# A hybrid decoder layer on 8 cores: the recurrent-branch tiles computed in fp32 on the two column sides of the array

### Which function is being tuned?

```python
h = rms_norm(x, attn_norm)                 # x: 512 tokens x 2048, float32
proj = h @ w_in                            # columns q|k|v (3x1024), z, a, b, xb (1024), yb (1024), two gates (2x2048)
q, k, v = split(silu(causal_conv4(qkv)))
o_gdn = rms_norm(gated_delta_rule(l2(q), l2(k), v, g, beta)) * silu(z)       # needs every earlier token of k, v
xc = causal_conv4(xb) + conv_b
r = sigmoid(blockdiag(xc, w_gate_a) + b_a); i = sigmoid(blockdiag(xc, w_gate_x) + b_x)
o_lru = associative_scan(a(r), b(r, i, xc)) * gelu(yb)                       # needs every earlier token of xb
merged = sigmoid(gate_gdn) * (o_gdn @ w_branch_gdn) + sigmoid(gate_lru) * (o_lru @ w_branch_lru)
x = x + merged @ w_out
x = x + square(relu(rms_norm(x, mlp_norm) @ w_up)) @ w_down
return rms_norm(x, final_norm)
```

### Which lines change?

- The x tiles take neither fp32r nor the split. Each block is multiplied in fp32 by two matmuls with a stationary side of 128x64, one on each 64-column side of the array, straight from the raw weights (`whole`).
- After the last v tile, VectorE adds `act_hi` and `act_lo` into one fp32 tensor `act_f` in 16 additions (job `join`). It lies on the room of `act_hi`; 8 slots (`w_joined`) lie on that of `act_lo`.
- 12 slots open there: these 8 and the 4 on the room of `w_hi` and `w_lo`. At the last two x tiles 8 open instead of 16. The whole number stays 34.
- An own tile g4 stands alone between v7 and x0; the g tiles move by one segment.
- From unit 5 on, the delta-rule matmuls of 128x128 are done as two of 128x64 on the two sides.
- The planned schedule counts 1.5 for two blocks of an x tile where it counted 1.3.

```diff
-EARLY, MORE, LATE = 2, 16, 2 * SPLIT
+EARLY, MORE, JOINED, LATE = 2, 8, 8, 2 * SPLIT
-DIRECT = "qyzgldouw"
+DIRECT = "qyzgldouwx"
@@ SEGMENTS
     ("v7", "q1"),
-    ("x0 x1", "g4 g5"),
-    ("x2 x3", "g6 g7-"),
-    ("x4 x5", "-g7 g0"),
+    ("", "g4"),
+    ("x0 x1", "g5 g6-"),
+    ("x2 x3", "-g6 g7"),
+    ("x4 x5", "g0"),
     ("x6 x7", "g1-"),
     ("", "-g1 g2 g3 l0 l1 l2 l3"),
@@
+SIDES_FROM = 5
-WIDE_TICK, OWN_TICK = 1.3, 0.45
+WIDE_TICK, X_TICK, OWN_TICK = 1.3, 1.5, 0.45
+        if (kind, index) == ("v", HEADS - 1):
+            put("join", m, end, [0.6 * k for k in range(KT)])
@@
-FIRST_AHEAD = (LAST_USE[0] + RAW + EARLY + GROUP - 1) // GROUP * GROUP
+FIRST_AHEAD = (SPLITS[-1] + RAW + EARLY + GROUP - 1) // GROUP * GROUP
+FREED_BY_X, FREED_BY_JOIN = -1, SPLITS[-1] + 8.5
-    opens += [LAST_USE[slot * GROUP // WIDE_K] for slot in range(MORE // GROUP)]
+    opens += [LAST_USE[slot] for slot in range(MORE // GROUP)] + [FREED_BY_JOIN] * (JOINED // GROUP)
     opens += [SPLITS[-1]] * (LATE // GROUP)
@@
-            act = sb("act", [P, KT, 2, T], F32R, before_merge)
-            act_hi, act_lo = act[:, :, 0, :], act[:, :, 1, :]
+            with ExitStack() as acts:
+                act_hi, act_lo = sb("act_hi", [P, KT, T], F32R, acts), sb("act_lo", [P, KT, T], F32R, acts)
+            act_f = sb("act_f", [P, KT, T], where=before_merge)
+            w_joined = sb("w_joined", [P, JOINED, PIECE], where=before_merge)
@@ in the loads
+                if freed_by == FREED_BY_JOIN:
+                    sp.wait_ge(act_joined, KT)
+                    return
@@ TensorE
+            def whole(n, j, q):
+                m, k0, first, last = PIECES[n][j]
+                bank = TILES[m][2]
+                for kk in range(q * WIDE_K // 2, (q + 1) * WIDE_K // 2):
+                    if m == X_TILES[0]:
+                        pe.wait_ge(act_joined, k0 + kk + 1)
+                    for rows in (slice(0, P // 2), slice(P // 2, P)):
+                        c0 = j * HALF + kk * P + rows.start
+                        mm = nc.tensor.matmul(ps[rows, bank, :], raw(n)[:, c0:c0 + P // 2], act_f[:, k0 + kk, :],
+                                              start=first and kk == 0, stop=last and kk == WIDE_K - 1)
+                return mm
@@
-            def heads(out4, lhs, rhs):
+            def heads(u, out4, lhs, rhs):
                 for h in range(GH):
-                    mm = nc.tensor.matmul(out4[:, h, :], lhs[:, h, :], rhs[:, h], start=True, stop=True)
+                    if u >= SIDES_FROM:
+                        mm = narrow(out4[:, h, :], lhs[:, h, :], rhs[:, h])
+                    else:
+                        mm = nc.tensor.matmul(out4[:, h, :], lhs[:, h, :], rhs[:, h], start=True, stop=True)
@@
-                            mm = wide(n, j, q)
-                    if n not in SPLIT_INDEX:
+                            mm = wide(n, j, q) if n in SPLIT_INDEX else whole(n, j, q)
+                    if q is None:
                         mm = direct(n)
@@ VectorE
+                    elif job == "join":
+                        if stage == 0:
+                            tile_wait(dve, index)
+                        tt(act_f[:, stage, :], act_hi[:, stage, :].bitcast(F32), act_lo[:, stage, :].bitcast(F32), ALU.add)\
+                            .then_inc(act_joined, 1)
```

More of the change, by code:

```diff
@@ L222, in build_schedule @@
                 tick_of.setdefault(2 * n + j, len(ticks))
-            spent = sum(OWN_TICK if q is None else WIDE_TICK for _, q in group)
+            spent = sum(OWN_TICK if q is None else X_TICK if tiles[a[0]][0] == "x" else WIDE_TICK for _, q in group)
             cum.append((cum[-1] if cum else 0.0) + spent)
@@ L307 @@
 SPLIT_INDEX = {n: i for i, n in enumerate(SPLITS)}
-FREED_BY_X = -1
+FIRST_AHEAD = (SPLITS[-1] + RAW + EARLY + GROUP - 1) // GROUP * GROUP
+FREED_BY_X, FREED_BY_JOIN = -1, SPLITS[-1] + 8.5
 def raw_slots():
     opens = [None] * (RAW // GROUP) + [FREED_BY_X] * (EARLY // GROUP)
-    opens += [LAST_USE[slot * GROUP // WIDE_K] for slot in range(MORE // GROUP)]
+    opens += [LAST_USE[slot] for slot in range(MORE // GROUP)] + [FREED_BY_JOIN] * (JOINED // GROUP)
     opens += [SPLITS[-1]] * (LATE // GROUP)
@@ L477, in build_program @@
         r_col_done, r_col_ready = sem("r_col_done"), sem("r_col_ready")
-        w_ab_ready, ab_parts_done, ab_parts_ready, ab_done = (sem("w_ab_ready"), sem("ab_parts_done"),
+        w_ab_ready, act_joined, ab_parts_done, ab_parts_ready, ab_done = (sem("act_joined"), sem("w_ab_ready"), sem("ab_parts_done"),
                                                                sem("ab_parts_ready"), sem("ab_done"))
@@ L536, in raw @@
             slot = RAW_SLOT[n]
-            for ring, length in ((w_raw, RAW), (w_early, EARLY), (w_more, MORE), (w_late, LATE)):
+            for ring, length in ((w_raw, RAW), (w_early, EARLY), (w_more, MORE), (w_joined, JOINED), (w_late, LATE)):
                 if slot < length:
@@ L876, in invert @@
                         pe.wait_ge(x_ready, 5 * u)
-                    heads(bank4(B_XT), ks, ks).then_inc(kk_done, 1)
+                    heads(u, bank4(B_XT), ks, ks).then_inc(kk_done, 1)
                 elif s >= 3 and s % 2 == 1:
@@ L915, in invert @@
                         pe.wait_ge(ors_ready, lasts_before(u))
-                    heads(bank4(B_R), ks, state).then_inc(ks_done, 1)
+                    heads(u, bank4(B_R), ks, state).then_inc(ks_done, 1)
             def apply(u, s):
@@ L923, in apply @@
                     pe.wait_ge(x_ready, 5 * u + 5)
-                    heads(bank4(B_R), xts, rhs).then_inc(xr_done, 1)
+                    heads(u, bank4(B_R), xts, rhs).then_inc(xr_done, 1)
                 elif s == 1:
@@ L927, in apply @@
                     pe.wait_ge(xr_copied, u + 1)
-                    heads(bank4(B_R), ltm_last, vnew).then_inc(lxr_done, 1)
+                    heads(u, bank4(B_R), ltm_last, vnew).then_inc(lxr_done, 1)
                 elif s == 2:
                     pe.wait_ge(lxr_copied, u + 1)
-                    heads(bank4(B_R), xts, prod_b).then_inc(vnew_done, 1)
+                    heads(u, bank4(B_R), xts, prod_b).then_inc(vnew_done, 1)
                 elif s == 3:
@@ L939, in apply @@
                     else:
-                        heads(bank4(B_R), kd, vnew).then_inc(state_done, 1)
+                        heads(u, bank4(B_R), kd, vnew).then_inc(state_done, 1)
                 elif s == 4 and last:
```

### Where does the old version spend its time?

How to read it: one execution, slowest core, us unless ns; L and a number is a source line. 1 busy time by engine, 2 the same in 40 slices (tenths; PEclk the granted TensorE clock), 3 DMA queues, 4 the chain that set the end, 5 groups by cost and what they waited for, 6 DMA issues and landing times.

```text
span 1049.1 us, 13983 instructions; the slowest of 8 cores (1042.6 to 1049.1 us)
## 1 busy us (share of the span) xinstructions
PE 880.9 (84%) x5802; PEld 480.1 (46%) x5802; DVE 389.2 (37%) x686; ACT 254.0 (24%) x378; POOL 17.1 (2%) x48
## 2 busy tenths in 40 slices
PE   4998999999999999999999998666666666666676
PEld 3677877766565566666764433121111111111122
DVE  4678665656465767766655201000000000000001
ACT  4556223332131154433433201111111100000000
POOL 2000100000000000000000000000000000000000
PEclk9999999999999999999999999999999999999999
DMA  9663467768887767868999999999999999999995
GB/s 274 161 211 101 113 136 184 202 155 240 184 230 160 184 188 216 212 168 225 264 328 338 334 291 340 338 337 336 341 343 323 341 341 335 337 338 341 343 338 202
DMA packets 69359, 272.15 MB, mean 259 GB/s; under 512 B 8592, under 2 KB 27024, under 8 KB 47536
## 3 DMA queue, kind: packets, MB, share of 16 engines
q1 hardware_dynamic: 67952, 266.99, 83.9%
q0 software_dynamic: 1344, 4.26, 1.0%
HBM read 266.45 MB, written 4.78 MB: 259 GB/s over the span
## 4 chain that ended last, share of the span: by engine, by line
PE 49%; DMA 41%; DVE 6%; issue 1%; ACT 1%; SPq 1%; DVEq 0%; ACTq 0%
PE ps L820 23%; DMA w_more<-w_stream_in 19%; DMA w_raw<-w_stream_in 15%; PE ps L849 13%; PE ps L856 5%; DMA w_late<-w_stream_in 4%; PE ps L861 4%; DMA w_early<-w_stream_in 3%; DVE y_t L1317 1%; PE ps L1016 1%; PE ps L1012 1%; PE ps L999 1%; SPq L680 1%; PE ps L991 1%; DVE w_lo L1308 0%
## 5 line engine op out<-in xcount | busy, mean ns | idle before, releaser
L820 PE MATMUL ps<-act,w_hi 128*128 128x512 f32 x768 | 259.1, 419 | 17.9 <-DVE w_lo L1308 13.9
L820 PEld LDWEIGHTS ps<-act,w_hi 128*128 128x128 f32 x768 | 140.8, 193 | 60.7 <-issue 24.5
L1644 DVE TENSOR_TENSOR x<-x,ps 128x256 f32<-128x256 f32 x8 | 3.4, 422 | 417.0 <-PE ps L856 417.0
L820 PE MATMUL ps<-act,w_lo 128*128 128x512 f32 x384 | 154.2, 402 | 0.0
L849 PE MATMUL ps<-w_raw,own_f 128*64 128x512 f32 x416 | 99.9, 600 | 0.0
L849 PE MATMUL ps<-w_more,u_f 128*64 128x512 f32 x256 | 62.8, 606 | 33.5 <-DMA w_more<-w_stream_in 33.4
L820 PEld LDWEIGHTS ps<-act,w_lo 128*128 128x128 f32 x384 | 73.7, 192 | 17.8
L849 PE MATMUL ps<-w_more,gate 128*64 128x512 f32 x224 | 55.2, 604 | 25.5 <-DMA w_more<-w_stream_in 25.5
L1308 DVE TENSOR_TENSOR w_lo<-w_raw,w_hi 128x1024 fp32r<-128x1024 f32 x42 | 51.3, 1222 | 45.3 <-ACT w_hi L1065 45.1
L849 PE MATMUL ps<-w_raw,gate 128*64 128x512 f32 x192 | 47.7, 605 | 23.8 <-DMA w_raw<-w_stream_in 23.8
L1231 ACT ACTIVATE own_sum<-ps 128x512 f32<-128x512 f32 x16 | 9.5, 597 | 230.9 <-PE ps L849 230.9
(11 more groups left out here) (272 smaller groups left out, 1014.6 us busy)
## 6 DMA issues: line engine op xcount, KB each, us to landing
w_more<-w_stream_in SPq DMA_DIRECT2D x80, 1024.0 KB, 9.3
w_raw<-w_stream_in SPq DMA_DIRECT2D x126, 512.0 KB, 7.8
w_raw<-w_stream_in SPq DMA_DIRECT2D x57, 1024.0 KB, 9.3
w_late<-w_stream_in SPq DMA_DIRECT2D x20, 1024.0 KB, 9.2
w_early<-w_stream_in SPq DMA_DIRECT2D x20, 512.0 KB, 7.7
w_early<-w_stream_in SPq DMA_DIRECT2D x10, 1024.0 KB, 9.1
kv_scratch<-s_t POOLq DMA_DIRECT2D x16, 256.0 KB, 5.8
x_raw<-x_t_in SPq DMA_DIRECT2D x3, 1024.0 KB, 15.1
```

The lines of the kernel that those rows point to most:

```text
L820: mm = nc.tensor.matmul(ps[:, bank, :], wt[:, SPLIT_INDEX[n] % SPLIT, w], a[:, k, :], start=first and kk == 0 and i == 0, stop=last and kk ...
```

### How long did it take before?

| | |
|---|---|
| time, three runs | 1046.97, 1068.64, 1112.42 us (median 1068.64) |
| profiled execution: its own time, its span | 1050.79 us, 1049.1 us |
| spans of the 8 cores | 1042.6 to 1049.1 us, granted clock 0.986 to 0.995 |
| TensorE matmul (PE) | 880.9 us busy, 84% |
| VectorE, ScalarE | 389.2 us (37%), 254.0 us (24%) |
| DMA | 272.15 MB, 259 GB/s over the span |
| chain that ended last | PE 49%, DMA 41%, DVE 6% |
| L820, the three fp32r matmuls of a wide block | 1152 instructions |
| L849, the fp32 matmuls of the own tiles | two records for each matmul |

### Faster or slower?

New time over old: 1.0104, so slower.

The changed kernel takes 1058.65 us (median of four runs, 1057.70 to 1060.20). Against the kernel before the ratio is 1.0104, 95% interval [1.0078, 1.0131]: about 11 us slower.

What follows compares the result with a forecast made beforehand. TensorE was taken to bound the x stage, then the stream at full rate to set the end. Stage 15 us later less 11 us given back is 4 us, so 1054 us from 1050, between 1036 and 1078.

Steps and rivals of the forecast that it cites:

- The TensorE term: x stage: 21 us more for 128 blocks, 7 us off for shape changes, 1 us for the join; ends some 15 us later.
- The other two terms: x stage on TensorE: saved changes of shape take 7 us off; the join may cost 1 us.
- The 24 pairs of changes: x stage: half of some 48 changes of shape there and back, 0.35 us each, gone; 7 us off.
- The removed splits: ScalarE and VectorE: the weight splits saved there were not on the path.
- The step that failed: Stream after the x stage: seven more pieces landed ahead, at 1.55 us each, give back 11 us.
- the ring: Weight pieces landed ahead at the x stage's end: about 31 of 34 slots, against about 24 before.
- The strongest way to slower: TensorE waits at x0, no shape changes saved: stage 30 us later, 8 given back, 1073 us; chance of slower 0.16.

### Why was the prediction wrong in size?

**Main cause.** The kernel became 11 us slower (ratio 1.0104 [1.0078, 1.0131]) because TensorE, which bounds the x stage, spends 0.86 us on an fp32 block where the three fp32r matmuls took 0.70. With the x matmuls cut to 416 of 512 tokens, so that a block costs 0.70 us again and all else stays, the kernel took 1043.0 us in place of 1058.65: the price of the block is 15.7 us of the time. All else that the change does is together worth 4 us to the good: that kernel is 4 us faster than the one before (1047.0 us). So what the slots give back, less what the change takes from the stream, covers only a part of the price of the block.

**The TensorE term came out near its forecast, partly by luck.** The forecast was 21 us more for 128 blocks, 7 us off for saved changes between 128 and 64 columns, 1 us for the addition of the halves: the x stage 15 us later. It ended 16 us later (552.0 against 536.0 us). The block measured 0.86 us as forecast, and in the form of one 128x128 matmul it measured 0.86 as well. The other two terms are less good. The 24 pairs of changes that were to be saved, at 0.35 us each, are 8.4 us and not 7; no wait of TensorE for the addition shows; and 20.5 us for the blocks less the 16.0 measured leaves about 4.5 us saved. That the changes cost something is borne out: with the unit matmuls back at 128 columns the kernel took 4.6 us more, with the x matmuls at 128 columns 6.5 us more.

The Trainium skill, FP8 and Floating Point Precision, section TensorE Precision Notes, gives true fp32 four passes through the array. If an fp32r matmul counts as one pass, a block goes from three to four; the traces agree that the block becomes dearer, 0.86 us in place of 0.70, but by a factor of 1.23 and not 1.33, as an fp32r matmul took 0.233 us and a quarter of the fp32 block 0.215. The Trainium skill, TensorEngine Tiling (Array Packing), section Key Properties, says that a change of the tiling mode drains TensorE; the traces are in keeping with that, with six of the fp32r matmuls at 1.60 us behind a 64-column group and 1.39 behind a 128-column one.

**The removed splits** were rightly said to be off the path: ScalarE and VectorE lost busy time (254.0 to 238.4 us, 389.2 to 380.4 us), and the x stage, in which TensorE is full, did not end sooner for it.

**The step that failed is the stream's.** The forecast said that the ring would stand at about 31 of 34 pieces at the end of the x stage, where it stood at 24 before, and that seven pieces of 1.55 us give back 11 us. The profiled runs gave back 16.0 - 8.4 = 7.6 us, five pieces, and the times 4 to 5 us. Its starting point was misread: it took the end of the x stage of before as just under 550 us, from a stretch of 30 us, and the chain has it at 536.0. From there to the last landing are 502.5 us, 324 pieces at 1.55 us, so 18 of the 480 were ahead of the 138 used and not 24; by the same count the changed kernel had 23 at 552.0 us. And two things were left out.

- The split also gave slots back early. Before, the slot of an x piece was free as soon as ScalarE and VectorE had made its halves, ahead of the product; in fp32 the raw weights are the operand and are held until the product is done. The early slots by themselves are worth more than forecast: with them opening as late as before, the changed kernel took 1072.4 us, 13.8 us more. That kernel is 25 us slower than the one of before with an x stage only 16 us later; the rest is 9 us. Taking the release at the split away from the kernel before made it 15 us slower (1062.1 against 1047.0 us), 8 us of it through a stop of TensorE that came along. So the 12 slots first make good some 9 us and only then gain 5. That the 9 us are the lost release is argued from these two runs and not measured in one. Up to 3 us of them may have another cause: the change also put the load of the last unit's inputs ahead of the first `w_more` loads in the queue, which stood there until 534.2 us although the held pair was free at 531.3.
- A free slot is not a filled one. The queue of loads is in order, and where a slot opens for the first time at the same piece as a held pair becomes free, the held pair came first and made it wait for the second x piece. The stream ran at 13 GB/s from 520 to 530 us and at 108 GB/s from 550 to 555 us, with its full rate being 341. Filling the new slot first, which puts one load of two pieces into the first of these holes, took the time to 1053.9 us, 4.7 us less. The rest of that hole stays: the queue stood there 8.9 us before the gate weights and 10.9 us before the inputs of the last unit, whose room TensorE was still using.

**The strongest way to slower**, a longer wait at x0 and no changes of shape saved, did not come about: the x stage ended 16 us later and not 30.

In all: 16 us for TensorE, 9 lost by the stream (the lost lead, as argued above), 14 given back by the slots, 11 us slower; forecast 15, nothing, 11 and 4.

### What carries over to other kernels?

In a stage bound by TensorE, count what TensorE takes for a block before all else: work taken from ScalarE and VectorE bought nothing here. A copy or split that stands between a landed tile and the matmul also releases the landing slot early; whoever feeds TensorE from the raw tile must count that lead against any slots gained. And count the pieces that are issued, in the order of the queue, at the moment when the stream takes over, not the slots that are open: a load order that puts a long-held slot ahead of a free one loses them again.

### What did the runs show of the hardware?

- An fp32 block of 128x128 weights and 512 columns takes 0.86 us, as one matmul or as two of 128x64 on the two sides; three fp32r matmuls of the same block take 0.70. At 416 columns the fp32 block takes 0.70.
- A change of shape costs about 0.2 us into 128 columns (1.60 against 1.39 us, 3.63 against 3.44) and 0.14 us into 64 (3.58 against 3.44 us, 0.61 against 0.47).
- When TensorE stood still for 7.8 us waiting for a load of 256 KB behind weight loads in the same queue, its granted clock fell: 0.70 on average from 530 to 540 us, and 0.50 from 535 to 540 us, the lower of its two levels (1.2 GHz).
